# Turning a layer's result on the way out, and moving small maps into a dense loop: a hybrid decoder step on one Trainium2 core

## The chip, the cores and the metric

The kernel runs on one core of one Trainium2 chip. The metric is device time in microseconds of one launch. TensorE multiplies and transposes, VectorE, ScalarE and GpSimd (POOL) do element-wise work, SyncE (SP) issues most transfers. Each engine takes its instructions in program order, and semaphores tie the engines together.

## The reference

One inference step of a two-layer trunk of width 1024 for a prompt of 1024 rows and 8 sample rows (so 1032 rows; 8 full row tiles of 128 and one of 8). The even layer is sparse attention plus a gated unit and ends in an output projection; the odd layer is RWKV-7 time mixing. Between them and at the end stands a layer norm of ALPHA * x + sublayer(x). What the change touches is the end of the even layer and this part of the odd one:

```python
x_prev = concat([shift_prev, x[:-1]]); xx = x_prev - x
xr, xw, xk, xv, xa, xg = (x + xx * mu[j] for j in range(6))
r, k, v, g = xr @ Wr, xk @ Wk, xv @ Wv, xg @ Wg           # 1024 x 1024 each
w_log = -softplus(-(w0 + tanh(xw @ w1) @ w2)) - 0.5        # w1: 1024 x 64, w2: 64 x 1024
decay = exp(-exp(w_log)); a = sigmoid(a0 + (xa @ a1) @ a2) # same shapes
```

Since exp(w_log) is sigmoid(w0 + ...) times exp(-0.5), both low-rank branches end in a sigmoid. Everything is in float32; the profile shows each matmul as two records.

## The kernel before

The program is a chain of stages, each a block with five instruction streams written out by hand, and a barrier between stages. Two matter.

**The even layer's last stage** (`phase_gate_out`, buffers `go_`). Steps s = 0 to 11 are a software pipeline over row tiles t. VectorE normalises the gated unit's rows of tile s, gates tile s-1 and finishes tile s-3: `finish(t)` adds the residual to the projection in PSUM, takes statistics, lets POOL take the power, lets ScalarE normalise (L1172), and applies gain and bias (L1253, L1254); then SP stores the rows of `y` to `x1` in memory (L1030). In step s TensorE does the second half of tile s-2's output projection (`project(s-2, 1)`, L1112, 8 matmuls), the mixing of tile s (L1084), the transposes of the source (L1099) and `project(s-1, 0)`, which waits until tile s-3 has been finished, as it takes over its PSUM bank. ScalarE copies the transposed source. The sample rows' attention (class `SampleAttend`) runs beside it; its value products (L946) stand in steps 6 and 7, ahead of the source transposes.

**The odd layer's first stage** (`phase_rwkv_in`, buffers `ri_`, `od_`). It opens by reading `x1` back, transposing it on TensorE (L1832) and copying it to `ri_xT` (L2183), channels on partitions. For each of six mixes `n` and three pieces of rows q (384, 384 and 264 wide), ScalarE scales the rows by `omu` = 1 - mu (`scale`, L1973) and VectorE adds mu times the rows one place earlier (`shift`, L2171). The order of the mixes is w, a, r, k, v, g. The mixed rows for w and a feed the low-rank inner products (L1844); ScalarE evicts them with tanh (L1980) or a copy (L1981). Then 24 items u (8 channel tiles of 128, three pieces each) make the second maps (L1853), ScalarE evicts them with a sigmoid (L1989), SP stores them to `e` and `a` (L1640), and SP loads them again item by item for the loop (L1623).

**The dense loop** runs over the same 24 items x. TensorE projects r, takes the norm sum of item x-1 (L1882), projects k (both L1860), and does the small products of item x-2 (L1901, L1908). ScalarE evicts, takes two exponentials of the running sum (L2000, L2004) and a root for item x-1 (L2017); root and exponential each need a table load. VectorE scans (L2202), multiplies R (L2210), and then does item x-1: L2215 to L2235, which need the root. After the loop come the mixes for v and g and their projections (L1956). Then follow the state recurrence (`phase_wkv`) and the output stage (`phase_out`), which the change touches only in where buffers lie.

Of the kernel before, what the change touches and what calls it, by code (L numbers as in the profile page):

```python
# [851 lines left out]
class SampleAttend:  # L852


    def __init__(self, nc, g, score_s, lrow, sb, sem, ident, ps, ps_back):
        self.nc, self.g, self.score_s, self.lrow, self.ident = nc, g, score_s, lrow, ident
        self.vc = sb("sb_vc", [P, DB, 2, AW])
        self.alibi = sb("sb_alibi", [DB, H, SKEYS])
# [6 lines left out]
        self.own_in, self.cache_in, self.pt_in = (sem(f"sb_{n}") for n in ("own_in", "cache_in", "pt_in"))  # L865
        self.link_v, self.shifted, self.exped, self.probs, self.tr, self.pT_d, self.pv, self.oT_d, self.back, self.done = (
            sem(f"sb_{n}") for n in ("link", "shifted", "exped", "probs", "tr", "pT_d", "pvd", "oT_d", "back", "done"))

    def loads(self, sp):
        g, s = self.g, self.g["h"][T:TA]  # L870
        sp.dma_start(self.pt[:], g["page_table"]).then_inc(self.pt_in, 16)
        sp.dma_start(self.alibi[:], g["c_alibi_s"]).then_inc(self.own_in, 16)
        sp.dma_start(self.v_s[:], s[:, COL_V:COL_V + AW]).then_inc(self.own_in, 16)
        sp.dma_start(self.ga[:], s[:, COL_GA:COL_GA + AW]).then_inc(self.own_in, 16)

    def pages(self, sp, part):
        if part == 0:
            sp.wait_ge(self.pt_in, 16)
        npool = self.g["cache_v"].shape[0]
        for b in (2 * part, 2 * part + 1):  # L880
            for pg in range(2):
                page = sp.value_load(self.pt[0:1, 2 * b + pg:2 * b + pg + 1], min_val=0, max_val=npool - 1)
                sp.dma_start(self.vc[:, b, pg, :], self.g["cache_v"][bass.ds(page, 1)].rearrange("o p d -> (o p) d")).then_inc(self.cache_in, 16)
# [5 lines left out]
    def logits(self, dve, part):  # L889
# [4 lines left out]
        if part == 0:  # L894
            dve.wait_ge(self.own_in, 16 * 3)
            link(nc.vector.tensor_tensor(lrow[:], lrow[:], self.alibi[:], ALU.add))
# [41 lines left out]
    def values(self, pe, b0):  # L938
        pe.wait_ge(self.pT_d, 1)
        pe.wait_ge(self.cache_in, 16 * 2 * DB)  # L940
        for b in range(b0, b0 + DB // 2):
            for ct in range(4):
                for pg in range(2):

                    k = (b * 4 + ct) * 2
                    last = self.nc.tensor.matmul(self.ps_v[:, k:k + 2], self.vc[:, b, pg, ct * P:(ct + 1) * P], self.pT[:, pg, 2 * ct:2 * ct + 2, b],  # L946
# [15 lines left out]
def phase_gate_out(nc, g, score_s, lrow, x_of):  # L962


    with ExitStack() as c:
# [27 lines left out]
        tr, srcT_d, mm = ([sem(f"{n}{i}") for i in range(2)] for n in ("tr", "srcT_d", "mm"))  # L993
# [4 lines left out]
        LAST = NT  # L998
        tok = lambda ap, t: ap[t * P:t * P + rows(t)]
# [3 lines left out]
        def _(sp):  # L1003
# [8 lines left out]
            def load_src(t):  # L1012
                if t == LAST:
                    return
                if t >= RING:
                    sp.wait_ge(tr[0], t - RING + 1)
# [37 lines left out]
            for s in range(1, NT + 4):  # L1054
                if s + 2 <= LAST:
                    load_uvg(s + 2)
                if s <= 4:
                    side.pages(sp, s - 1)
# [18 lines left out]
        def _(pe):  # L1077
# [8 lines left out]

            def transposes(t, hf):
# [7 lines left out]
                if t:  # L1095
                    pe.wait_ge(srcT_d[hf], t)
# [5 lines left out]
            def project(t, hf):  # L1102
                m, k = rows(t), t % 2
                pe.wait_ge(srcT_d[hf], t + 1)
# [19 lines left out]
            for s in range(NT + 3):  # L1124
                if s == LAST + 2:
                    project(LAST, 0)
                if s >= 2:
                    project(s - 2, 1)
                if s < NT:
                    mixed(s)  # L1130
                if s == 5:
                    side.turn(pe)
                if s in (6, 7):
                    side.values(pe, 4 * (s - 6))
# [11 lines left out]
                elif 3 <= s <= LAST:  # L1146
                    project(s - 1, 0)

        @block.scalar
        def _(act):  # L1150
            def turned(t, hf):
                m = rows(t)
                act.wait_ge(tr[hf], t + 1)
                if t >= 2:
                    act.wait_ge(mm[hf], t - 1)
                nc.scalar.copy(srcT[:, t % 2, hf * 4:hf * 4 + 4, 0:m],
                               ps_t[hf][:].rearrange("p (j n) -> p j n", j=4)[:, :, 0:m]).then_inc(srcT_d[hf], 1)

            turned(0, 0)
            turned(1, 0)  # L1160
            for s in range(NT + 4):
# [6 lines left out]
                if s >= 3:  # L1168
# [6 lines left out]
                if s == LAST + 1:  # L1175
                    turned(LAST, 0)
                if 1 <= s <= LAST + 1:
                    turned(s - 1, 1)
                if 2 <= s < LAST:
                    turned(s, 0)  # L1180

        @block.gpsimd
        def _(pool):
            nc.gpsimd.memset(nhalf[:], -0.5).then_inc(half_d, 1)
            pool.wait_ge(half_d, 1)
# [17 lines left out]
        def _(dve):  # L1203
# [16 lines left out]
            def gate(t):  # L1220
# [3 lines left out]
                if t >= RING:  # L1224
                    dve.wait_ge(tr[1], t - RING + 1)
# [10 lines left out]
            def finish(t):  # L1236
# [5 lines left out]
                if t >= 2:  # L1242
                    dve.wait_ge(stored[k], 16 * (t // 2))
                for half in range(2):
# [38 lines left out]
def phase_out(nc, g, sh):  # L1283
# [5 lines left out]
    with ExitStack() as c:  # L1289
# [4 lines left out]
        srcT = sb("srcT", [P, 2, KD, P])  # L1294
        y = sb("y", [P, 2, D])
        gam, bet = sb("gam", [P, D]), sb("bet", [P, D])
# [26 lines left out]
        def _(sp):  # L1323
# [8 lines left out]
            sp.dma_start(gam[:], g["ln_g"][1].partition_broadcast(P)).then_inc(g_in, 16)  # L1332
            sp.dma_start(bet[:], g["ln_b"][1].partition_broadcast(P)).then_inc(g_in, 16)
# [125 lines left out]
BIG = 13 * QP * QP * CL  # L1459
# [7 lines left out]
class Shared:  # L1467


    def __init__(self, nc, c):  # L1470
        sb = lambda n, s: c.enter_context(nc.sbuf_tensor(n, s, F32))
        self.ident, self.eye, self.mb = sb("od_ident", [P, P]), sb("od_eye", [P, CL]), sb("od_mb", [P, 2, CL])
# [11 lines left out]
        self.src = self.big[:, 4 * one:13 * one].rearrange("p (t d) -> p t d", t=NT + 1)  # L1484
        self.S = self.w[:, 1].rearrange("p k n -> p (k n)").rearrange("p (v k) -> p v k", v=HD)
# [18 lines left out]
def phase_rwkv_in(nc, g, sh):  # L1504


    with ExitStack() as c:
        sb = lambda n, s, d=F32: c.enter_context(nc.sbuf_tensor(f"ri_{n}", s, d))
        sem = phase_semaphores(nc, c, "ri_")
        ident, smp, pcs, w, big = sh.ident, sh.smp, sh.pcs, sh.w, sh.big  # L1510
        same, reset = sb("same", [P, P]), sb("reset", [P, PIECES[0][1]])
        xT = sb("xT", [P, KD, T + 1])
        xs, prv, dS, tS = (sb(n, [P, KD, DB]) for n in ("xs", "prv", "dS", "tS"))
        xm = sb("xm", [P, 2, KD, TA])
        mu, omu = sb("mu", [P, 6, KD]), sb("omu", [P, 6, KD])
# [1343 lines left out]
```

## Time and profile before

| | |
|---|---|
| median of 3 runs | 2185.47 us (2183.77 to 2185.55) |
| the profiled execution: time | 2195.87 us |
| its span | 2193.8 us |
| mean granted TensorE clock | 0.897 |
| TensorE busy | 1832.5 us (84%) |
| VectorE busy | 1243.5 us (57%) |
| ScalarE busy | 582.0 us (27%) |
| POOL busy | 402.5 us (18%) |

The shares are means over stages with different limits, so they say little about one stage. "Busy" for TensorE counts the matmul records; weight loads run beside them and are listed apart. In a timeline an entry gives its start, how long it lasted, the engine, the line, the operation, the number of instructions merged into it and, in brackets, how long the engine had been idle before it and what released it.

### The profile page before, as it was taken

How to read it: one execution, taken by the hardware profiler on the slowest of the kernel's cores; microseconds unless marked ns; L12 is line 12 of the kernel's file. 1: busy time of each engine (PE TensorE's matmuls, PEld its weight loads, DVE VectorE, ACT ScalarE, POOL GpSimd, SP SyncE). 2: the span in 40 equal slices, each digit the busy share in tenths (PEclk: the TensorE clock that was granted, in tenths of full speed). 3: DMA queues.
4: the chain of work that ended last, by engine and by line, in shares of the span. 5: the costliest groups of instructions: out<-in, count | busy, mean ns of one | idle time of the engine just before them, and what ended most of it. 6: DMA issues, size and time to landing. Idle time of an engine off the chain costs nothing. (4 is left out here: it accounts for less than half of the span.)

```text
span 2193.8 us, 30598 instructions
## 1 busy us (share of the span) xinstructions
PE 1832.5 (84%) x11638; PEld 1061.9 (48%) x11638; DVE 1243.5 (57%) x2313; ACT 582.0 (27%) x1163; POOL 402.5 (18%) x376
## 2 busy tenths in 40 slices
PE   8999476899993899799747999977989977764977
PEld 4445234444442687447233666653454445653432
DVE  2000064888998765473467667677544244654287
ACT  0000004500012553121145555562121113432100
POOL 0001110000013554110000333320004222323030
PEclk9999688999996999797876999997989887987989
DMA  4200724212301100831175344434647275766401
GB/s 180 72 34 32 192 92 137 77 39 72 116 34 69 39 21 10 321 116 44 46 149 174 106 123 144 142 128 109 142 128 212 73 178 140 182 148 179 176 29 72
DMA packets 276431, 245.58 MB, mean 112 GB/s; under 512 B 131980, under 2 KB 229164, under 8 KB 276028
## 3 DMA queue, kind: packets, MB, share of 16 engines
q1 hardware_dynamic: 272276, 232.57, 36.0%
q0 software_dynamic: 2976, 9.02, 1.2%
q10 hardware_dynamic: 1040, 2.10, 0.4%
q8 instruction: 92, 1.51, 0.3%
q14 instruction: 47, 0.39, 0.1%
HBM read 161.53 MB, written 86.63 MB: 113 GB/s over the span
## 5 line engine op out<-in xcount | busy, mean ns | idle before, releaser
L1860 PE MATMUL ri_ps<-ri_xm,od_w 128*128 128x384 f32 (+1 forms) x768 | 233.0, 458 | 0.1
L555 PE MATMUL ix_ps<-ix_src,ei_xT 128*128 128x512 f32 x512 | 223.8, 599 | 9.4 <-DMA ix_src<-in_e_w_in 9.4
L1956 PE MATMUL ri_ps<-od_w,ri_xm 128*128 128x512 f32 x512 | 228.4, 609 | 0.0
L186 PE MATMUL ei_ps<-ei_w,ei_xT 128*128 128x512 f32 (+1 forms) x432 | 189.0, 600 | 4.0 <-DMA ei_w<-in_e_w_in 4.0
L1860 PEld LDWEIGHTS ri_ps<-ri_xm,od_w 128*128 128x128 f32 x768 | 145.1, 191 | 73.8 <-issue 2.3
L633 DVE TENSOR_SCALAR_CACHE_REDUCE ix_flags<-score,ix_cand 128x384 bf16<-128x384 f32 (+1 forms) x186 | 163.7, 942 | 12.2 <-DVE ix_cand L650 12.0
L555 PEld LDWEIGHTS ix_ps<-ix_src,ei_xT 128*128 128x128 f32 x512 | 98.0, 192 | 132.7 <-issue 123.0
L1956 PEld LDWEIGHTS ri_ps<-od_w,ri_xm 128*128 128x128 f32 x512 | 100.0, 196 | 125.5 <-issue 125.4
L1112 PE MATMUL go_psm<-go_w,go_srcT 128*128 128x512 f32 (+1 forms) x288 | 135.9, 632 | 4.5 <-DVE go_y L1254 4.2
L186 PEld LDWEIGHTS ei_ps<-ei_w,ei_xT 128*128 128x128 f32 (+1 forms) x432 | 77.8, 181 | 114.4 <-issue 114.4
L199 DVE COPY ei_stage<-ei_ps 128x512 f32<-128x512 f32 (+2 forms) x18 | 10.6, 588 | 196.5 <-PE ei_ps L186 196.5
L770 PE MATMUL at_pss<-at_kz,qT 128*128 128x512 f32 (+3 forms) x192 | 79.9, 528 | 31.5 <-POOL at_kz L722 31.5
L730 POOL TENSOR_TENSOR at_bias<-at_alibi,score 128x128 f32<-128x128 f32 (+7 forms) x64 | 91.9, 1436 | 74.9 <-ACT at_alibi L791 74.3
L1112 PEld LDWEIGHTS go_psm<-go_w,go_srcT 128*128 128x128 f32 (+1 forms) x288 | 54.9, 194 | 79.0 <-issue 76.8
L2413 PE MATMUL wk_i<-od_big 64*64 64x128 f32 (+1 forms) x1024 | 70.2, 353 | 20.6 <-DVE wk_ak L2588 8.4
L361 PE MATMUL sa_psga<-sa_w,ei_xT 128*128 128x512 f32 x128 | 60.3, 635 | 30.7 <-DMA sa_w<-in_e_w_in 30.7
L1382 PE MATMUL co_psm<-od_w,co_srcT 128*128 128x512 f32 (+1 forms) x144 | 68.4, 631 | 17.1 <-DVE co_y L1436 16.9
L840 DVE CUSTOM_DVE_ANT_0 at_s<-at_pss,at_bias 128x128 f32<-128x128 f32 (+7 forms) x64 | 48.4, 756 | 49.1 <-PE at_pss L770 48.8
L2171 DVE SCALAR_TENSOR_TENSOR ri_xm<-ri_xT,ri_mu,ri_xm 128x384 f32<-128x384 f32 (+1 forms) x144 | 70.9, 567 | 6.2 <-ACT ri_xm L1973 5.8
L760 PE MATMUL at_pso<-at_v,at_pT 128*128 128x64 f32 x576 | 73.3, 274 | 0.0
L2269 DVE TENSOR_TENSOR ri_xT<-ri_xT,ri_ps 128x512 f32<-128x512 f32 (+1 forms) x18 | 11.6, 642 | 108.1 <-ACT ri_xT L2089 108.0
L760 PEld LDWEIGHTS at_pso<-at_v,at_pT 128*128 128x128 f32 x576 | 71.9, 197 | 0.3 <-issue 0.2
(329 smaller groups left out, 3010.6 us busy)
## 6 DMA issues: line engine op xcount, KB each, us to landing
ix_src<-in_e_w_in SPq DMA_DIRECT2D x4, 2048.0 KB, 11.1
scratch_h<-ix_stage SPq DMA_DIRECT2D x32, 256.0 KB
od_w<-in_c_w_in SPq DMA_DIRECT2D x16, 512.0 KB, 5.7
od_w<-in_c_w_in SPq DMA_DIRECT2D x4, 2048.0 KB, 8.8
ei_w<-in_e_w_in SPq DMA_DIRECT2D x3, 2048.0 KB, 19.3
scratch_h<-ei_stage POOLq DMA_DIRECT2D x24, 256.0 KB, 2.3
ix_src<-scratch_h SPq DMA_DIRECT2D x3, 2048.0 KB, 9.2
go_uvg<-scratch_h SPq DMA_DIRECT2D x8, 768.0 KB, 10.5
```

The costliest lines, as they stand in the source:

```text
L186: last = nc.tensor.matmul(ps[n % NB][0:rows(t), 0:cw], xT[:, kd, t * P:t * P + rows(t)], rhs, start=(kd == 0), stop=(kd == KD - 1))
L555: last = nc.tensor.matmul(ps[n % NB][:], xT[:, kd, t * P:(t + 1) * P], w_rest[s % 2][:, kd], start=(kd == 0), stop=(kd == KD - 1))
L633: link(nc.vector.tensor_scalar(flags[:, at:at + x.shape[1]], x, s, 0.0, op, ALU.add, accum_out=cnt[:, j:j + 1]), wait=j == NTOP - 1)
L730: nc.gpsimd.tensor_tensor(bias[:, u % 2, 0:n], alibi[:, u % 2, 0:n], score[:, OFF[i]:OFF[i] + n], ALU.add).then_inc(bias_d, 1)
L760: last = nc.tensor.matmul(ps_o[i % 2][:, h * HD:(h + 1) * HD], pT[:, n % 4, j * P:(j + 1) * P], v[:, k0 + j, h * HD:(h + 1) * HD], start=( ...
L770: last = nc.tensor.matmul(ps_s[u % 2][:, s0:s0 + w], qT[:, h // 2, i * P:(i + 1) * P], kz[:, h, s0:s0 + w], start=True, stop=True)
L1112: last = nc.tensor.matmul(ps_m[k][0:m, cs], srcT[:, k, kd, 0:m], w[:, kd, cs], start=(kd == 0), stop=(kd == KD - 1))
L1382: last = nc.tensor.matmul(ps_m[k][0:m, hf * AW:(hf + 1) * AW], srcT[:, k, kd, 0:m], wo[hf][:, kd], start=(kd == 0), stop=(kd == KD - 1))
L1860: last = nc.tensor.matmul(out[:, 0:wd], w[:, ct % 2, kd, i * P:(i + 1) * P], xm[:, i, kd, lo:lo + wd], start=(kd == 0), stop=(kd == KD - 1))
L1956: last = nc.tensor.matmul(out[:], xm[:, j, kd, t * P:(t + 1) * P], w[:, a, kd], start=(kd == 0), stop=(kd == KD - 1))
L2171: nc.vector.scalar_tensor_tensor(xm[:, n % 2, kd, lo:lo + m], xT[:, kd, lo:lo + m], mu[:, MIX[n], kd:kd + 1], xm[:, n % 2, kd, lo:lo + m], ...
L2413: return nc.tensor.matmul(out, lhsT, rhs, start=start, stop=stop, skip_group_check=True)
```

## The change

1. The even layer's last stage turns its own result: TensorE transposes the finished rows of tile s-4 after `project(s-2, 1)`, ScalarE copies them to a shared buffer `rows_T` ahead of the normalisation of tile s-3. The two PSUM banks for transposes are shared by sources and results (`turns`, `count`). The odd layer reads `rows_T` instead of reading and transposing `x1`. To make room, the sample attention's value pages are kept for 4 rows at a time, the ALiBi table shares their buffer, and the second value group moves to the end of step 7.
2. The low-rank inner rows come from unmixed rows: the weights are scaled instead, by 1 - mu and by mu, and the two products, one on the rows and one on the rows a place earlier, are summed in PSUM. Both branches share one matmul of 128 output columns. The mixes w and a go.
3. The second maps move into the dense loop, in one PSUM bank: `low_rank(x+1, 0)` ahead of r and `low_rank(x+1, 1)` ahead of k. They no longer go through memory.
4. The sigmoid becomes 0.5 * tanh(z / 2) + 0.5: ScalarE does the tanh, VectorE one more pass over both branches ahead of the scan.
5. Parameters are loaded as rows and transposed; some buffers of later stages lie in `rows_T`.

```diff
 # phase_gate_out, TensorE
-            for s in range(NT + 3):
+            for s in range(NT + 5):
...
-                if s >= 2:
+                if 2 <= s <= LAST + 2:
                     project(s - 2, 1)
+                if s >= 4:
+                    result(s - 4)
                 if s < NT:
                     mixed(s)
...
-                if s in (6, 7):
-                    side.values(pe, 4 * (s - 6))
+                if s == 6:
+                    side.values(pe, 0)
...
+                if s == 7:
+                    side.values(pe, 4)
+            def result(t):
+                m = rows(t)
+                pe.wait_ge(y_d, t + 1)
+                for hf in range(2):
+                    bank(hf, "y", t)
+                    for j in range(4):
+                        kd = hf * 4 + j
+                        last = nc.tensor.transpose(ps_t[hf][:, j * P:j * P + m], y[0:m, t % 2, kd * P:(kd + 1) * P], ident[0:m, 0:m])
+                    last.then_inc(tr[hf], 1)
 # phase_gate_out, ScalarE
-                if s >= 3:
+                if s >= 4:
+                    result(s - 4)
+                if 3 <= s <= LAST + 3:
                     t = s - 3
+            def result(t):
+                for hf in range(2):
+                    act.wait_ge(tr[hf], count[hf]["y", t])
+                    nc.scalar.copy(rows_T[:, hf * 4:hf * 4 + 4, at:at + m],
+                                   ps_t[hf][:].rearrange("p (j n) -> p j n", j=4)[:, :, 0:m]).then_inc(turned[hf], 1)
 # phase_rwkv_in, TensorE
+            for q in range(2):
                 for kd in range(KD):
+                    for i, (m, at) in enumerate(((w1o, 1), (w1m, 0))):
+                        lo = q * AW + at
+                        last = nc.tensor.matmul(ps[4 + q][:], m[:, kd].rearrange("p i n -> p (i n)"), xT[:, kd, lo:lo + AW], start=(kd == 0 and i == 0), stop=(kd == KD - 1 and i == 1))
+            def low_rank(x, j):
+                ct, q = item(x)
+                lo, wd = PIECES[q]
+                n = 2 * x + j
+                if n:
+                    pe.wait_ge(lo_ev, n)
+                if q == 0 and j == 0:
+                    pe.wait_ge(w2_in[ct % 2], 32 * (ct // 2 + 1))
+                nc.tensor.matmul(ps_lo[:, 0:wd], w2[half(j), ct % 2], hid[half(j), lo:lo + wd], start=True, stop=True).then_inc(lo_mm, 1)
...
                 if x < ITEMS:
+                    if x + 1 < ITEMS:
+                        low_rank(x + 1, 0)
...
                     nc.tensor.matmul(ps_n[:, 0:wd], same[:], sq[:, 0:wd], start=True, stop=True).then_inc(n_mm, 1)
                 if x < ITEMS:
+                    if x + 1 < ITEMS:
+                        low_rank(x + 1, 1)
 # phase_rwkv_in, ScalarE
-                nc.scalar.activation(lst[:, u % 2, i, 0:wd], ps[(2 * u + i) % NB][:, 0:wd], ACT.Sigmoid, bias=cols[:, i, ct:ct + 1])
+                nc.scalar.activation(ea[:, x % 3, j, 0:wd], ps_lo[:, 0:wd], ACT.Tanh, scale=0.5, bias=cols[:, j, ct:ct + 1]).then_inc(lo_ev, 1)
...
                     nc.scalar.activation(em[:, p, 0:n], cs[:, 0:n], ACT.Exp, scale=-DECAY).then_inc(em_d, 1)
+                    if x + 1 < ITEMS:
+                        low_rank(x + 1, 0)
...
                     nc.scalar.copy(r_sb[:, p, 0:wd], ps_r[p][:, 0:wd]).then_inc(r_ev, 1)
+                    if x + 1 < ITEMS:
+                        low_rank(x + 1, 1)
 # phase_rwkv_in, VectorE, ahead of the scan
-                    dve.wait_ge(ea_in[x % 3], 32 * (x // 3 + 1))
+                    dve.wait_ge(lo_ev, 2 * x + 2)
+                    step(nc.vector.tensor_scalar(ea[:, x % 3, :, 0:wd], ea[:, x % 3, :, 0:wd], 0.5, 0.5, ALU.mult, ALU.add), ea_d, x + 1)
```

## Rows read from the trace of the kernel before

**Rows 1.** Busy time by stretch: last stage, opening, dense loop, its tail.

```profile
885.00:1092.70 207.70, 182.54 (x636) 101.75 (x636) 113.61 (x175) 28.99 (x37) 21.00 (x28) 0.86 0.34 125
1092.70:1196.68 103.98, 57.05 (x273) 30.08 (x273) 74.97 (x176) 47.17 (x97) 0.14 (x2) 0.68 0.64 164
...
1196.68:1466.00 269.32, 269.32 (x1371) 180.46 (x1372) 180.78 (x228) 144.42 (x245) 87.53 (x125) 0.99 0.44 137
1466.00:1498.30 32.30, 8.59 (x87) 7.02 (x86) 29.20 (x50) 21.88 (x47) 6.87 (x11) 0.56 0.14 42
```

The columns are the stretch, its length, then busy time and instructions of PE, PEld, DVE, ACT and POOL, the granted TensorE clock, the DMA share and GB/s.

**Rows 2.** Timeline of TensorE in the even layer's last stage.

```profile
937.31 1.04 PE L1099 MATMUL go_pst<-go_ident,go_src 128*128 128x128 f32 x8
940.50 15.67 PE L1112 MATMUL go_psm<-go_w,go_srcT 128*128 128x512 f32 x32 [2.15 <-DVE go_y L1254]
956.01 1.89 PE L1084 MATMUL go_psx<-go_vn,go_wsT 128*128 128x64 f32 x16
...
959.48 13.97 PE L1112 MATMUL go_psm<-go_w,go_srcT 128*128 128x512 f32 x32 [0.70 <-DVE go_y L1254]
...
978.68 15.51 PE L1112 MATMUL go_psm<-go_w,go_srcT 128*128 128x512 f32 x32 [1.39 <-DVE go_y L1254]
...
1025.85 10.37 PE L946 MATMUL go_pss<-go_sb_pT,go_sb_vc 128*128 128x2 f32 x64
...
1067.93 13.90 PE L1112 MATMUL go_psm<-go_w,go_srcT 128*8 128x512 f32 x32
```

**Rows 3.** TensorE alone in two microseconds: busy time, granted clock, DMA share, GB/s.

```profile
942.00:944.00 2.00, 2.00 (x4) 0.50 0.94 274
```

**Rows 4.** Timeline of ScalarE, VectorE and SP at that stage's end.

```profile
1053.62 0.59 ACT L1156 COPY go_srcT<-go_pst 128x512 f32<-128x512 f32 x1 [5.77 <-PE go_pst L1099]
1058.64 1.24 ACT L1172 ACTIVATE go_y<-go_y,go_off,go_rstd 128x1024 f32<-128x1024 f32 x1 [4.44 <-DVE go_off L1251]
...
1061.17 1.22 DVE L1254 TENSOR_TENSOR go_y<-go_y,go_bet 128x1024 f32<-128x1024 f32 x1
...
1081.92 0.68 DVE L1246 SCALAR_TENSOR_TENSOR go_y<-go_res,go_psm 8x512 f32<-8x512 f32 x1 [6.60 <-PE go_psm L1112]
...
1092.69 0.35 SPq L1593 DMA_DIRECT2D od_ident<-c_ident  x1
```

**Rows 5.** Timelines of the odd layer's opening, engine by engine.

```profile
1151.42 2.73 DVE L2166 TENSOR_SCALAR ri_xm<-ri_xT,ri_omu 128x384 f32<-128x384 f32 x8
...
1196.68 17.48 PE L1860 MATMUL ri_ps<-ri_xm,od_w 128*128 128x384 f32 x48
```

**Rows 6.** Timelines of one item in the dense loop.

```profile
1308.48 0.92 PE L1901 MATMUL ri_ps<-od_big 64*64 64x64 f32 x24
...
1310.02 5.41 PE L1860 MATMUL ri_ps<-ri_xm,od_w 128*128 128x384 f32 x16
1315.26 0.81 PE L1882 MATMUL ri_ps<-od_big,ri_same 128*128 128x384 f32 x2
1315.90 5.32 PE L1860 MATMUL ri_ps<-ri_xm,od_w 128*128 128x384 f32 x16
...
1315.96 1.28 ACT L2017 ACT_TABLE_LOAD   x1
1317.25 0.49 ACT L2017 ACTIVATE od_big<-ri_ps 128x384 f32<-128x384 f32 x1
...
1324.95 0.69 DVE L2202 TENSOR_TENSOR_SCAN od_big<-ri_reset,od_big 128x256 f32<-128x256 f32 x1
...
1326.00 0.40 ACT L2004 ACTIVATE od_big<-od_big 128x256 f32<-128x256 f32 x1
```

**Rows 7.** Timelines of ScalarE and TensorE: the tanh, and one item of second maps.

```profile
1145.43 0.47 ACT L1980 ACTIVATE od_big<-ri_ps 64x384 f32<-64x384 f32 x1
...
1165.00 1.05 ACT L1989 ACTIVATE od_big<-ri_ps,ri_cols 128x384 f32<-128x384 f32 x2 [1.78 <-PE ri_ps L1853]
...
1163.27 1.65 PE L1853 MATMUL ri_ps<-od_big 64*128 64x384 f32 x4 [0.28 <-ACT od_big L1989]
```

More of the change, by code:

```diff
@@ L998, in phase_gate_out @@
         LAST = NT
+        turns = [[("src", 0), ("src", 1)], []]
+        for s in range(1, NT + 5):
+            for hf in range(2):
+                if 0 <= s - 4 <= LAST:
+                    turns[hf].append(("y", s - 4))
+                t = s if 2 <= s < LAST else LAST if s == LAST + 1 else None
+                if hf == 0 and t is not None:
+                    turns[0].append(("src", t))
+                if hf == 1 and s - 1 <= LAST:
+                    turns[1].append(("src", s - 1))
+        count = [{item: n + 1 for n, item in enumerate(q)} for q in turns]
         tok = lambda ap, t: ap[t * P:t * P + rows(t)]
@@ L1103, in project @@
                 m, k = rows(t), t % 2
[L1104 removed]
+                pe.wait_ge(turned[hf], count[hf]["src", t])
                 if hf == 0 and t >= 2:
@@ L1845, in _ @@
                 last.then_inc(hid_mm, 1)
+            pe.wait_ge(trc, 3)
+            for kd in range(KD):
+                for i, (m, x) in enumerate(((w1o, xs), (w1m, prv))):
+                    last = nc.tensor.matmul(ps[6][:, 0:DB], m[:, kd].rearrange("p i n -> p (i n)"), x[:, kd], start=(kd == 0 and i == 0), stop=(kd == KD - 1 and i == 1))
+            last.then_inc(hid_mm, 1)
             pe.wait_ge(hid_ev, 6)
-            for u in range(ITEMS):
-                ct, q = item(u)
+            def low_rank(x, j):
+                ct, q = item(x)
@@ L2184, in _ @@
-            dve.wait_ge(trc, NTR)
-            dve.wait_ge(c_in, 16 * NC)
-            dve.wait_ge(zero_d, 2)
-            step(nc.vector.tensor_tensor(dS[:], prv[:], xs[:], ALU.subtract), ready, 1)
-            step(nc.vector.tensor_scalar(omu[:], mu[:], -1.0, 1.0, ALU.mult, ALU.add), ready, 2)
-            step(nc.vector.tensor_scalar(cols[:, 5], cols[:, 3], -1.0, 1.0, ALU.mult, ALU.add), ready, 3)
-            for n, q in order[0:12]:
+                    step(nc.vector.tensor_tensor(tS[:], dS[:], mu[:, MIX[n]].unsqueeze(2).broadcast_to([P, KD, DB]), ALU.mult), smix, 2 * n - 3)
@@ L2191, in _ @@
+            for n, q in order[0:6]:
                 shift(n, q)
-            dve.wait_ge(lo_mm, ITEMS)
+            dve.wait_ge(c_in, 32)
             for x in range(ITEMS + 1):
```

312 lines of the change are left out of this document (147 added, 165 removed).

## The prediction

> **What bounds the kernel now.** I read the busy time by stretch first, then each engine's timeline at the edges of the stretches, then who waits for whom. [Rows 1] hold the four stretches that the change touches. Three answers differ. In the even layer's last stage TensorE is busy 182.5 of 207.7 us, but at three places it waits for a finished row tile, 2.15, 0.70 and 1.39 us [rows 2]. In the opening of the odd layer nothing is full: TensorE is busy 57 of 104 us at a mean clock of 0.68, and VectorE, 75 us, makes the mixed inputs [rows 1]. In the dense loop of 24 items TensorE is busy 269.3 of 269.3 us [rows 1]: whatever is added there is paid, and whatever another engine saves there is not. So I cost each stretch by its own limit: the last stage by the loop TensorE → VectorE → ScalarE → VectorE → TensorE, the opening by its chain to the first dense matmul, the loop by TensorE or by the longest chain that has to close once per item.
>
> **The last stage (adds).** Per tile eight transposes: 1.04 us at full clock [rows 2]. Nine tiles make 9 us. The order costs more. ScalarE now copies result s-4 before it normalises tile s-3, and that copy waits for TensorE's second projection half of step s. So tile s-3 is ready only after the result group: last copy 0.59 and its hand-over, ScalarE 1.24, two VectorE passes 2.5, hand-overs 0.1 [rows 4], 4.4 us in all. TensorE meanwhile has the mix (1.89) and the source transposes (1.04) [rows 2] and then needs just that tile. Each step thus waits about 1.5 us, and where small work and waiting add up the clock falls: the same 32 records take 15.67 us after the 2.15 us wait (13.97 after the 0.70 us one) [rows 2], 1.7 to 1.9 us more: right after that wait the granted clock is 0.50, 1.2 GHz [rows 3]. Walked through in the trace's times:
>
> - step 4: result ends 957.1, tile 1 at 961.5 instead of 959.4: 2.1 late, and the clock falls (1.7);
> - step 5: tile 2 releases TensorE at 982.7 instead of 978.7: 4.0 late; step 6: one group more, 5.1;
> - step 7: group, wait 1.7, clock: 7.4 late at projection 6. The second value group (64 records, 10.37 us [rows 2]) now stands behind it, so VectorE, which reads those values before it finishes tile 5, is later;
> - step 8: tile 5 needs the result group at 1063.7 and 4.4 us: projection 7 starts 14.8 late;
> - step 9: again group, 4.4 us, nothing to fill it: the last tile's projection, 1067.93 in the trace [rows 2], starts 21.5 late;
> - step 10: two us of clock, the group and 4.4 us: the last finish, which began at 1081.92 and led to the next stage at 1092.69 [rows 4], begins 28.5 late. The last 8-row result hides beside its store.
>
> Sum **+28.5**. Four falls of the clock are in it (8 us), so the low end is +20; two more give +33. The cache pages move behind a wait for the first value group, on SP with a store behind them; they have some 30 us, so I take 0. Pages 0 wait for one 2.3 us VectorE pass: 0 too.
>
> **The opening (removes and adds).** The stretch took 104 us: x1 back from memory, 20 transposed tiles, 48 scalings on ScalarE and as many additions on VectorE around the hidden rows, then 24 items of second maps to and from memory, 39 us, where ScalarE needs 1.05 us for two and TensorE 1.65 for the four records [rows 7]. The new chain, from the stage's start: parameter rows landed and turned, `omu` made, 7.6 (nine SP issues of about 0.5 and a landing near 2.4); four scalings of 128x512, 0.7 each by the nearest pass (0.68 [rows 4]), 10.5; 64 records of 512 columns at 0.427 (13.65 for 32), 27.3, plus 2.7 at the low clock; the sample's 32 small records at 0.163 (10.37 for 64 [rows 2]), 5.2; two small evictions, 0.6: 46.3. Two second maps in one bank, each TensorE 1.5 at the low clock and ScalarE 0.7, 4.3, and one more, 1.2: first dense matmul at 51.8 instead of 104.0, **-52**. ScalarE's 32 scalings ahead of q=2 (19.6 us) and VectorE's additions end under the hidden rows: cost 0, and 4 us if the hidden rows ended before 36. Bounds: 44 (no slow clock, rows land at 5) to 60 (weights in 256-byte packets land 8 late). The dense work starts cold in both (48 records in 17.48 us against 15.4) [rows 5].
>
> **The loop (adds).** (a) TensorE. A 384-column product of two records costs 0.64 between its neighbours (1315.26 to 1315.90), the same for 264 columns 0.44 [rows 6]. Per channel tile 2 x (0.64 + 0.64 + 0.44) = 3.44, eight times less the first: +26.2, all paid. Half-height operands are only seen waiting [rows 7]; by 0.41 a record they would cost 33.
>
> (b) The chain. One bank holds all second maps, so TensorE's product (x+1,1) waits for ScalarE's tanh (x+1,0), which stands behind both exponentials of item x, hence behind VectorE's scan. That scan stands behind the products of item x-2, they behind its root, and the root, in ScalarE's queue, now behind tanh (x,1) of the step before. From release to release, 384 columns: TensorE 1.06 (hand-over, weights, 0.81), tanh 0.66, table load 1.30, root 0.51, VectorE from the root's end to the scan 7.2 (1317.74 to 1324.95), the new halving pass 0.71 (0.34 for 384 columns [rows 5], so 0.54 for 768, with its end and wait), scan 0.96, exponentials and tanh 1.47 [rows 6, 7]: 13.9. With the real widths: 11.7, 13.0 and 13.9 for q = 0, 1, 2. TensorE's own work for the same steps is 13.8, 11.7 and 12.2 (two projections of 5.25 or 3.65, the small products 1.54 or 1.08, and the new ones). So q = 1 and 2 wait 1.3 and 1.7 us, 3.0 per channel tile, seven times: +21. Before, nothing of TensorE waited for this item's scan. Loop **+47**; +42 if every link is 0.1 shorter, +26 if the chain never binds, +60 at the dear end of (a) with the clock falling.
>
> (c) SP loses the stores and loads of `e` and `a`, which VectorE's R sometimes waited behind; TensorE waited for none of it: 0. The memset, `c_in` and the aliases of buffers between stages: 0. The tail's VectorE-bound 32 us [rows 1] gains one halving pass: +1.
>
> The Trainium skill, "ScalarE: Activation LUTs", "What ACT_TABLE_LOAD costs", puts a switch of set at about 2.66 us, a 1.28 us load and a drain. Here the load starts at 1315.96 and the root at 1317.25 [rows 6]: 1.28 and no drain. By the page the chain would be 1.4 longer per binding step and the sum 20 us higher; I go by the row. "Table sets" has tanh in exp's set, and by that rule no load is added; the trace agrees so far that the tanh at 1145.43 ran with no load ahead of it [rows 7], the last transcendental before it being an exponential.
>
> **Sum.** 28.5 - 52 + 47 + 1 = +24. The profiled execution took 2195.87 (span 2193.8), 10.4 above the median; 2220 on its scale, **2209.5** on the median's.
>
> **Rivals.**
>
> - A. Held engines cost nothing: ScalarE's queue order binds in neither place, because tile and scan are early enough. Last stage +12 (transposes and the late value group), loop +26: 12 - 52 + 26 + 1 = -13, 2172, **faster**. For it: waits now are only 0.7 to 2.2 us. Against: both waits are in program order, and 4.4 against 2.9 us, 13.9 against 12.2 leave no slack. It decides once 29 of the 37 us are hidden.
> - B. The loop alone stays bound by TensorE: +3, 2189.
> - C. The last stage alone hides its wait: +8, 2194.
> - D. The clock falls in the loop's waits: up to 2 us each, partly inside the next wait, 7 steps of each kind: +8, 2218. For it: 1.39 us with small work around it was enough once (978.68 [rows 2]); against: here dense work is on both sides. The Trainium skill, "TensorE: Matmul & The Clock Gate", "Part 4", says a transpose doesn't count as busy; the fall at 940.50, after two groups of small work, agrees, and by it the inserted groups would cost the same +8 in the last stage.
> - E. Table switches: were tanh outside exp's set, four loads more per item, 5.1 us, 3.9 of it in the chain, 22 times: about +110, 2300. The tanh without a load [rows 7] speaks against it.
> - F. The unmixed rows save less: parameter rows 4 us late and the low clock through half the hidden rows, 13.7 us instead of 2.7: opening -37, sum +39, 2225.
>
> **How the numbers follow.** Forecast as summed 0.52 (own range 2200 to 2220), A 0.11, B 0.11, C 0.07, D 0.12, E 0.02, F 0.05. Slower by over 0.2% (4.4 us, about what a measurement of this kernel can tell): 0.49 of the forecast's 0.52, D, E, F, 0.05 of C and 0.03 of B, 0.76. Same: 0.03 of the forecast, 0.02 of C, 0.04 of B, 0.09. Faster: A and 0.04 of B, 0.15. The range from 2184 to 2228 leaves out A and E and takes in the other cases.
>
> **What would show it.** Right: TensorE idle before project (t,0) in the last stage, released by the y pass, and that stage 25 to 30 us longer; the first projection about 52 us after the stage's start; in the loop TensorE waits released by tanh, 1 to 2 us in two of three items, period 40.6 instead of 33.7 us per channel tile; 23 roots' loads and about 22 exponentials' loads. Wrong: a loop of 296 us with TensorE full (B), last stage +12 (C), loads doubled (E), the clock under 0.95 in the loop (D), hidden rows over 38 us (F).

## The result, and the profile after the change

The changed kernel takes 2210.9 us (2207.66 to 2215.84 in 4 runs); the kernel before took 2185.5 us beside it. The ratio is 1.0112, with a 95% interval from 1.0082 to 1.0142: **18 to 31 us slower**, 25 by the medians. The forecast was 2209.5, and slower had 0.76.

First the windows by stretch of the changed kernel, with the columns of [rows 1]: last stage, opening, dense loop, tail.

```profile
886.60:1116.70 230.10, 193.30 (x708) 111.35 (x708) 113.61 (x175) 36.99 (x55) 20.95 (x27) 0.86 0.32 113
1116.70:1168.23 51.53, 41.04 (x111) 20.12 (x111) 29.42 (x65) 26.66 (x56) 0.11 (x1) 0.76 0.43 85
1168.23:1484.30 316.07, 312.92 (x1465) 193.98 (x1464) 187.34 (x251) 161.39 (x286) 89.23 (x125) 0.99 0.30 89
1484.30:1516.30 32.00, 7.81 (x83) 6.58 (x83) 28.87 (x49) 21.06 (x45) 6.86 (x11) 0.55 0.14 43
```

Against [rows 1] the opening has halved, the loop has grown by 47 us with TensorE busy for 312.92 of 316.07 us, and in the last stage TensorE has 11 us more work in 22 us more time. To compare runs exactly I measured the same stretches from fixed records, for every kernel of this study. "Last stage" begins at the projection that waits 2.15 us (940.50 in [rows 2]) and ends at the next stage's first SP issue; "opening" ends at the first dense product, "loop" at the first product for v and g; "period" is the time of a channel tile's three items in the loop.

| kernel | last stage | opening | loop | period | v, g stage | state recurrence | span |
|---|---|---|---|---|---|---|---|
| before | 152.19 | 103.99 | 301.67 | 34.17 | 278.37 | 246.21 | 2193.8 |
| after | 174.61 | 51.50 | 348.08 | 40.05 | 281.60 | 237.12 | 2206.9 |
| normalise first | 157.56 | 51.46 | 348.13 | 40.05 | 281.60 | 240.28 | 2194.8 |
| tanh first | 174.64 | 51.37 | 344.43 | 39.68 | 281.90 | 240.64 | 2203.7 |
| full rows | 177.92 | 48.57 | 339.94 | 39.32 | 280.62 | 244.98 | 2202.1 |
| sigmoid | 174.79 | 49.90 | 395.73 | 45 to 48 | 280.28 | 241.15 | 2252.8 |
| half the hidden product | 177.97 | 39.15 | 347.44 | 40.05 | 282.14 | 243.24 | 2201.7 |
| values back | 173.82 | 48.63 | 348.23 | 40.05 | 281.74 | 240.82 | 2206.6 |
| first three together | 157.92 | 48.65 | 327.01 | 37.65 | 282.01 | 238.35 | 2163.7 |
| the three, values back | 159.35 | 49.15 | 327.61 | 37.65 | 280.49 | 243.17 | 2174.1 |

After minus before: last stage +22.4, opening -52.5, loop with its tail +46.4, v and g +3.2, state recurrence -9.1, and 2.6 elsewhere: +13.1, the difference of the two spans. The recurrence took 237 to 245 us in the nine profiles of the new code, 241 on average, so much of its -9.1 is how one execution differs from another; with one profile of before, this can't be told exactly. The profiled execution of before lay 10 us above its median, as the prediction noted. Without the recurrence the stretches give +22, near the medians' +25. Stretches that an edit doesn't touch differ between profiles too: the opening took 51.50, 51.46, 51.37 and 48.63 us in the changed kernel and with normalise first, tanh first and values back, which have it alike.

**The last stage after.** TensorE's timeline: start, length, line, records, and in brackets the idle time before and what ended it. L1147 is `project`, L1120 the transposes of the result, L951 the value products.

```profile
942.12 13.97 PE L1147 MATMUL go_psm<-go_w,go_srcT 128*128 128x512 f32 x32 [2.15 <-DVE go_y L1305]
...
961.44 13.97 PE L1147 MATMUL go_psm<-go_w,go_srcT 128*128 128x512 f32 x32 [1.86 <-DVE go_y L1305]
...
980.76 13.97 PE L1147 MATMUL go_psm<-go_w,go_srcT 128*128 128x512 f32 x32 [0.64 <-DVE go_y L1305]
...
1064.10 15.67 PE L1147 MATMUL go_psm<-go_w,go_srcT 128*128 128x512 f32 x32 [3.03 <-DVE go_y L1305]
1085.12 15.44 PE L1147 MATMUL go_psm<-go_w,go_srcT 128*8 128x512 f32 x32 [3.27 <-DVE go_y L1305]
...
1105.97 1.97 PE L1120 MATMUL go_pst<-go_ident,go_y 128*128 128x128 f32 x8 [4.38 <-DVE go_y L1305]
1113.79 1.02 PE L1120 MATMUL go_pst<-go_ident,go_y 8*128 8x8 f32 x8 [5.86 <-DVE go_y L1305]
```

Why it waits 3.03 us at 1064.10 is in the timelines of ScalarE and VectorE: L1203 copies the result, L1221 normalises, L1302 makes the offset that the normalisation needs, L1304 and L1305 are the two passes on `y`.

```profile
1059.23 1.08 ACT L1203 COPY rows_T<-go_pst 128x512 f32<-128x512 f32 x2 [24.54 <-PE go_pst L1120]
1060.19 1.25 ACT L1221 ACTIVATE go_y<-go_y,go_off,go_rstd 128x1024 f32<-128x1024 f32 x1
```

```profile
1055.08 0.16 DVE L1302 SCALAR_TENSOR_TENSOR go_off<-go_mv,go_rstd 128x1 f32<-128x1 f32 x1 [0.66 <-POOL go_rstd L1250]
1061.47 1.23 DVE L1304 TENSOR_TENSOR go_y<-go_y,go_gam 128x1024 f32<-128x1024 f32 x1 [6.24 <-ACT go_y L1221]
```

The offset was there at 1055.24, and ScalarE was idle. It normalised at 1060.19, because the copy ahead of it in its queue waited until 1059.23 for TensorE.

**The opening after.** TensorE's hidden rows (L1865), a second map of three, and the first dense product, 51.50 us after the stage's start at 1116.73:

```profile
1126.66 30.70 PE L1865 MATMUL ri_ps<-rows_T,od_big 128*128 128x512 f32 x64 [2.15 <-DVE od_big L2220]
...
1161.96 1.65 PE L1883 MATMUL ri_ps<-od_big,ri_w 64*128 64x384 f32 x2 [0.46 <-ACT od_big L2013]
...
1168.23 8.07 PE L1889 MATMUL ri_ps<-ri_xm,od_w 128*128 128x384 f32 x16
```

**The loop after.** TensorE at one item: L1883 is a second map, L1889 a projection, L1914 the norm sum.

```profile
1213.69 0.61 PE L1914 MATMUL ri_ps<-od_big,ri_same 128*128 128x264 f32 x2
1214.61 0.91 PE L1883 MATMUL ri_ps<-od_big,ri_w 64*128 64x384 f32 x2 [0.31 <-ACT od_big L2027]
1215.45 5.43 PE L1889 MATMUL ri_ps<-ri_xm,od_w 128*128 128x384 f32 x16
```

The map takes 0.84 us from its start to its neighbour's, where I had 0.64. It waits 0.31 us, in one item of three, where I had 1.3 and 1.7 in two of three.

### The profile page after: what moved, and what is told of

It is laid out like the page before. It is cut to its first block and busy times, and to the rows that moved or that the text cites. A ratio compares the mean times of both kernels' runs of the same rounds, so it can differ in the third digit from the quotient of the medians.

```text
span 2206.9 us, 30452 instructions
## 1 busy us (share of the span) xinstructions
PE 1867.7 (85%) x11639; PEld 1073.8 (49%) x11639; DVE 1202.7 (54%) x2225; ACT 584.9 (27%) x1179; POOL 404.3 (18%) x376
## 5 line engine op out<-in xcount | busy, mean ns | idle before, releaser
L1889 PE MATMUL ri_ps<-ri_xm,od_w 128*128 128x384 f32 (+1 forms) x768 | 237.4, 463 | 0.0
L555 PE MATMUL ix_ps<-ix_src,rows_T 128*128 128x512 f32 x512 | 223.4, 598 | 9.5 <-DMA ix_src<-in_e_w_in 9.5
L1989 PE MATMUL ri_ps<-od_w,ri_xm 128*128 128x512 f32 x512 | 227.4, 607 | 0.0
L186 PE MATMUL ei_ps<-ei_w,rows_T 128*128 128x512 f32 (+1 forms) x432 | 187.9, 597 | 3.9 <-DMA ei_w<-in_e_w_in 3.9
L1889 PEld LDWEIGHTS ri_ps<-ri_xm,od_w 128*128 128x128 f32 x768 | 143.3, 191 | 90.7 <-issue 24.8
L555 PEld LDWEIGHTS ix_ps<-ix_src,rows_T 128*128 128x128 f32 x512 | 97.9, 192 | 132.5 <-issue 122.8
L1989 PEld LDWEIGHTS ri_ps<-od_w,ri_xm 128*128 128x128 f32 x512 | 99.5, 195 | 125.0 <-issue 124.8
L1147 PE MATMUL go_psm<-go_w,go_srcT 128*128 128x512 f32 (+1 forms) x288 | 135.1, 629 | 13.1 <-DVE go_y L1305 12.8
L186 PEld LDWEIGHTS ei_ps<-ei_w,rows_T 128*128 128x128 f32 (+1 forms) x432 | 77.4, 180 | 113.5 <-issue 113.5
L1147 PEld LDWEIGHTS go_psm<-go_w,go_srcT 128*128 128x128 f32 (+1 forms) x288 | 54.0, 191 | 87.1 <-issue 86.7
L2451 PE MATMUL wk_i<-od_big 64*64 64x192 f32 (+1 forms) x1024 | 69.8, 351 | 18.7 <-DVE wk_ak L2626 7.8
L361 PE MATMUL sa_psga<-sa_w,rows_T 128*128 128x512 f32 x128 | 59.1, 625 | 31.0 <-DMA sa_w<-in_e_w_in 31.0
L1431 PE MATMUL co_psm<-od_w,rows_T 128*128 128x512 f32 (+1 forms) x144 | 70.5, 646 | 16.3 <-DVE rows_T L1485 16.3
L801 ACT ACTIVATE at_s<-at_s,at_nmx 128x128 f32<-128x128 f32 (+7 forms) x64 | 49.6, 775 | 78.2 <-DVE at_nmx L843 77.9
L507 POOL TENSOR_TENSOR ix_stage<-ix_stage,ix_sig 128x512 f32<-128x512 f32 (+1 forms) x9 | 11.5, 1287 | 312.4 <-ACT ix_stage L595 312.4
```

What stands on the lines that cost most here:

```text
L186: last = nc.tensor.matmul(ps[n % NB][0:rows(t), 0:cw], xT[:, kd, t * P:t * P + rows(t)], rhs, start=(kd == 0), stop=(kd == KD - 1))
L361: last = nc.tensor.matmul(ps_ga[t % 3][:], xT[:, kd, t * P:(t + 1) * P], w[:, kd], start=(kd == 0), stop=(kd == KD - 1))
L555: last = nc.tensor.matmul(ps[n % NB][:], xT[:, kd, t * P:(t + 1) * P], w_rest[s % 2][:, kd], start=(kd == 0), stop=(kd == KD - 1))
L1147: last = nc.tensor.matmul(ps_m[k][0:m, cs], srcT[:, k, kd, 0:m], w[:, kd, cs], start=(kd == 0), stop=(kd == KD - 1))
L1431: last = nc.tensor.matmul(ps_m[k][0:m, hf * AW:(hf + 1) * AW], srcT[:, k, kd, 0:m], wo[hf][:, kd], start=(kd == 0), stop=(kd == KD - 1))
L1889: last = nc.tensor.matmul(out[:, 0:wd], w[:, ct % 2, kd, i * P:(i + 1) * P], xm[:, i, kd, lo:lo + wd], start=(kd == 0), stop=(kd == KD - 1))
```

## The experiments

Each is the changed kernel with the edit shown, timed against the kernel before.

### Normalise first

```diff
 # phase_gate_out, ScalarE, step s
-                if s >= 4:
-                    result(s - 4)
                 if 3 <= s <= LAST + 3:
...
                     nc.scalar.activation(y[0:m, k], y[0:m, k], ACT.Identity, scale=rstd[0:m, k:k + 1], bias=off[0:m, k:k + 1]).then_inc(norm_d, 1)
+                if s >= 4:
+                    result(s - 4)
```

> Only the order in ScalarE's queue of the even layer's last stage changes: it normalises tile s-3 before it copies result s-4. The changed kernel's last stage is 22.4 us longer than before the change. Theory (the copies hold the normalisation back, and TensorE then waits for the finished tile): 10 to 13 us of that go, the rest (nine groups of transposes, 9 us, and the late value group) stays; the kernel near 2199. Rival (the transposes and the moved value group are the whole cost, the queue order binds nowhere): at most 2 us less, 2209 to 2211. Rival on the other side: the source transposes now wait for the result copies, which come later, and the stage gets longer by 3 us or more.

Measured: 2194.03 us, ratio 1.0022 (1.0006 to 1.0038), so still 1 to 8 us slower than the kernel before; the last stage fell from 174.61 to 157.56, the other stretches to L1989 stayed within 0.1 us. Its ScalarE timeline at the same place (the normalisation is L1219 here), and TensorE's:

```profile
1054.18 1.24 ACT L1219 ACTIVATE go_y<-go_y,go_off,go_rstd 128x1024 f32<-128x1024 f32 x1 [21.34 <-DVE go_off L1302]
1057.80 1.07 ACT L1203 COPY rows_T<-go_pst 128x512 f32<-128x512 f32 x2 [2.38 <-PE go_pst L1120]
```

```profile
1059.48 13.90 PE L1147 MATMUL go_psm<-go_w,go_srcT 128*128 128x512 f32 x32
...
1075.38 13.90 PE L1147 MATMUL go_psm<-go_w,go_srcT 128*8 128x512 f32 x32
```

The normalisation now runs when its offset is there, 3.6 us ahead of the copies. The projections of tiles 7 and 8 wait for no tile and run at full clock. The theory's direction holds and its size was too small: 17.1 of 22.4 us were the queue order, not 10 to 13. I had added 9 us for the transposes and more for the moved values; only 5.4 us are left for both.

### Tanh first

```diff
 # phase_rwkv_in, ScalarE, item x
+                    if x + 1 < ITEMS:
+                        low_rank(x + 1, 0)
                     act.wait_ge(cs_d, x + 1)
...
                     nc.scalar.activation(em[:, p, 0:n], cs[:, 0:n], ACT.Exp, scale=-DECAY).then_inc(em_d, 1)
-                    if x + 1 < ITEMS:
-                        low_rank(x + 1, 0)
```

> In the dense loop ScalarE takes tanh (x+1,0) ahead of item x's first exponential, so that it no longer stands behind VectorE's scan of item x. Theory (a chain of tanh, root and scan holds TensorE in two of three items): TensorE's waits for tanh, about 1.7 us per channel tile with their hand-overs, go; period 38.3 to 38.5 instead of 40.05 us, loop 10 to 13 us shorter, kernel near 2199. Rival (the second maps' own TensorE time is the whole cost, what is idle is noise of the order): period 40 still, 2209 to 2211. Rival: the exponentials stand now behind the second map, the scan's consumers are late, and TensorE waits for its small products instead: period 40 or more with waits released by VectorE.

Measured: 2205.37 us, ratio 1.0066 (1.0050 to 1.0081). The loop fell by 3.65 us, the period from 40.05 to 39.68. In TensorE's timeline no wait is left, at this place or elsewhere in the loop:

```profile
1209.30 0.61 PE L1914 MATMUL ri_ps<-od_big,ri_same 128*128 128x264 f32 x2
1209.84 0.91 PE L1883 MATMUL ri_ps<-od_big,ri_w 64*128 64x384 f32 x2
```

So the chain held TensorE for 0.37 us per channel tile, not for 1.7, and not for the prediction's 3.0. Both numbers of mine were wrong; the period of 39.68 us is TensorE's own work with maps of 64 rows. By the ratios the kernels lie 10 us apart, but the intervals all but touch, and the profiles show 3.65.

### Full rows

```diff
-        w2 = sb("w2", [P, 2, P])
+        w2 = sb("w2", [P, 2, 2, P])       # the other branch's 64 rows are zero
...
-                nc.tensor.matmul(ps_lo[:, 0:wd], w2[half(j), ct % 2], hid[half(j), lo:lo + wd], start=True, stop=True)
+                nc.tensor.matmul(ps_lo[:, 0:wd], w2[:, ct % 2, j], hid[:, lo:lo + wd], start=True, stop=True)
```

> The second maps get weights of 128 rows, with zeros in the other branch's 64, and read all of the hidden rows; same results, same columns. In the changed kernel such a map costs 0.84 us (384 columns) and 0.64 us (264) from its neighbour's start to the next. Theory (a product on 64 rows between products on 128 costs some 0.2 us more than its columns): 0.64 and 0.44; six maps save 1.2 us per channel tile where TensorE binds, but the chain through tanh still holds two of the three items, so that 3 to 10 us come back, kernel 2201 to 2208. Rival (the 0.2 us is a turn between banks or between short groups): 0.84 and 0.64 as now, 2211.

Measured: 2203.39 us, ratio 1.0061 (1.0041 to 1.0080); loop 8.1 us shorter, period 39.32. Its TensorE timeline (lines are two higher: L1885 the map):

```profile
1247.25 0.61 PE L1916 MATMUL ri_ps<-od_big,ri_same 128*128 128x264 f32 x2
1248.65 0.91 PE L1885 MATMUL ri_ps<-od_big,ri_w 128*128 128x384 f32 x2 [0.79 <-ACT od_big L2029]
1249.40 5.32 PE L1891 MATMUL ri_ps<-ri_xm,od_w 128*128 128x384 f32 x16
```

The map costs 0.72 to 0.75 us to its neighbour's start instead of 0.84, and TensorE now waits 0.79 and 0.35 us per channel tile for tanh. The chain is real: in the changed kernel it was only a little longer than TensorE's own time, and a cheaper TensorE uncovers more of it.

### Sigmoid

```diff
-ACT.Tanh, scale=0.5, bias=cols[:, j, ct:ct + 1]
+ACT.Sigmoid, bias=cols[:, j, ct:ct + 1]
 # and VectorE's halving pass and the halving of the bias are left out
```

> The second maps end in a sigmoid on ScalarE again instead of tanh and VectorE's halving pass; nothing else changes. Theory (sigmoid lies in another table set than exp and root): four more table loads per item, 1.28 us each, 5 us of ScalarE per item and about 4 of it in the chain that holds TensorE: loop 85 to 120 us longer, kernel 2295 to 2330. Rival (the loads are hidden, since ScalarE is busy little more than half of the loop): at most 10 us longer. Rival (sigmoid shares a set): 2200 to 2205, without the halving pass.

Measured: 2262.65 us, ratio 1.0337 (1.0316 to 1.0358), loop 47.7 us longer. ScalarE's groups of table loads in the loop, with busy time and the mean of one in nanoseconds, and then a row of the changed kernel, which has only these and 22 ahead of the root (L2062):

```profile
L2027 ACT ACT_TABLE_LOAD x45 | 57.7, 1283 | 0.8
L2041 ACT ACT_TABLE_LOAD x22 | 28.2, 1283 | 0.4
L2049 ACT ACT_TABLE_LOAD x22 | 28.2, 1283 | 0.4
L2062 ACT ACT_TABLE_LOAD x22 | 28.2, 1283 | 0.4
```

```profile
L2041 ACT ACT_TABLE_LOAD x21 | 26.9, 1283 | 0.4
```

111 loads instead of 43 are three more per item, not four: the load ahead of the root had been there. They add 87 us to ScalarE, and 48 reach the end. The theory's kind is right, its size was about twice too big: the other 39 were hidden. The edit also takes VectorE's halving pass out of the chain, and how much that gives back was not measured by itself.

### Half the hidden product

```diff
-                    for i, (m, at) in enumerate(((w1o, 1), (w1m, 0))):
-                        lo = q * AW + at
-                        last = nc.tensor.matmul(ps[4 + q][:], m[:, kd].rearrange("p i n -> p (i n)"), xT[:, kd, lo:lo + AW], start=(kd == 0 and i == 0), stop=(kd == KD - 1 and i == 1))
+                    lo = q * AW + 1
+                    last = nc.tensor.matmul(ps[4 + q][:], w1o[:, kd].rearrange("p i n -> p (i n)"), xT[:, kd, lo:lo + AW], start=(kd == 0), stop=(kd == KD - 1))
```

> The hidden rows of the two low-rank branches are made from the unmixed rows with the weights scaled by 1 - mu alone; the products on the rows one place earlier are left out for the prompt's rows, so 32 of 64 records of 512 columns go (the output is that of a layer without this part). Theory (the opening is this product's chain, and behind it ScalarE's 48 scalings would end 3 to 4 us later than TensorE): 15.4 us of TensorE go, the first dense product comes about 12 us sooner, 39 to 40 us after the stage's start instead of 51.5. Rival (ScalarE's and VectorE's mixing are hidden even then): 15.4 us sooner, 36 us. Rival (mixing already sets the opening's end): at most 5 us sooner.

Measured in one profiled run: the opening took 39.15 us instead of 51.50, 12.35 less, as the theory had it. ScalarE's timeline shows what sets the end then: the 16 scalings run without a gap into the last eviction of hidden rows (L2011, L2012). TensorE's shows its hidden rows (L1864) and the first map (L1882):

```profile
1142.76 6.49 ACT L2004 ACTIVATE ri_xm<-rows_T,ri_omu 128x256 f32<-128x256 f32 x16
1149.28 0.59 ACT L2011 ACTIVATE od_big<-ri_ps 64x512 f32<-64x512 f32 x1
1149.89 0.59 ACT L2012 ACTIVATE od_big<-ri_ps 64x512 f32<-64x512 f32 x1
```

```profile
1127.89 17.02 PE L1864 MATMUL ri_ps<-rows_T,od_big 128*128 128x512 f32 x32 [2.15 <-DVE od_big L2219]
...
1150.93 1.65 PE L1882 MATMUL ri_ps<-od_big,ri_w 64*128 64x384 f32 x2 [2.00 <-ACT od_big L2012]
```

That the 12 us came out is partly luck. The theory took 15.4 us off TensorE, half of 30.70, and gave 3 to 4 back to ScalarE. The hidden rows got 13.68 us shorter (17.02 against 30.70), and the wait ahead of the first map went from 0.46 to 2.00 us: ScalarE's scalings cost 1.5 us here, not 3 to 4.

### Values back

```diff
-                if s == 6:
-                    side.values(pe, 0)
+                if s in (6, 7):
+                    side.values(pe, 4 * (s - 6))
...
-                if s == 7:
-                    side.values(pe, 4)
```

> The changed kernel with only the second value group back at its old place, ahead of the source transposes of step 7. Theory (behind projection 6 it holds back VectorE's finish of tile 5, and the finished tile is what TensorE waits for next): last stage 2 to 5 us shorter, kernel 2206 to 2209. Rival (TensorE does the same work in either order, what is late there is late by ScalarE's queue): within 1 us, 2210 to 2212.

Measured: 2205.78 us, ratio 1.0080 (1.0059 to 1.0101); last stage 173.82, 0.8 less, while executions of the unchanged stage took 174.61 to 177.97. The rival holds: the place of the second value group costs nothing that shows. (It leads by 0.8 us, less than two unchanged stages differ.) The kernel's total says no more, since the interval overlaps that of the change.

### The first three together

The three edits above (normalise first, tanh first, full rows) in one kernel.

> Three edits together: ScalarE normalises tile s-3 ahead of the result copies in the last stage, takes tanh (x+1,0) ahead of the first exponential in the loop, and the second maps read 128 rows with zero padding. Theory (the last stage's 17.1 us come from the queue order alone, and in the loop the chain and the half-height maps are separate costs): last stage from its first waiting projection on 157 to 158 us, period per channel tile 37.9 us instead of 40.05, so 17 us of the loop, 34 us in all; kernel near 2177, ratio to the kernel before 0.994 to 0.998. Rival (once TensorE's maps are cheaper the next link of the chain, scan to scan, holds the loop): period 38.8 or more, 26 us in all or less, kernel 2184 or more, no faster than before the change.

Measured: **2167.1 us, ratio 0.9912 (0.9893 to 0.9930)**, 19 us faster than the kernel before, and faster than the 0.994 to 0.998 that I expected. The last stage lost 16.7 us and the loop 21.1, where the two loop edits alone had lost 3.65 and 8.1: more than their sum, since each alone uncovered the other's limit. From 1144.99 to 1440.00 TensorE is never idle, and at the item shown above its timeline has neither wait nor gap:

```profile
1260.55 0.61 PE L1916 MATMUL ri_ps<-od_big,ri_same 128*128 128x264 f32 x2
1261.00 0.81 PE L1885 MATMUL ri_ps<-od_big,ri_w 128*128 128x384 f32 x2
1261.64 5.32 PE L1891 MATMUL ri_ps<-ri_xm,od_w 128*128 128x384 f32 x16
```

The period is 37.65: 3.48 more than before, where the prediction had 3.44 for six maps. My expectation of 37.9 was 0.25 too long. The two stretches give 37.8 of the 43.2 us between this profiled span and that of the changed kernel; the rest lies in stretches that no edit touched.

### The three, and the values back

> The same three edits, and the second value group stands again ahead of the source transposes of step 7. Theory (its place matters only while the tiles are late, and here they are early): last stage within 1 us of that of the three edits alone, kernel near 2177. Rival (the group keeps VectorE from tile 5): last stage 2 to 4 us shorter, kernel 2173 to 2175.

Measured: 2173.92 us, ratio 0.9929 (0.9911 to 0.9947); last stage 159.35 against 157.92, 1.4 longer where the theory had at most 1. By the intervals, which overlap, the place of the values is worth nothing that shows here either.

## Why the prediction came out

The total was right, and partly by luck. Two errors in the loop cancelled. And the four stretches that the forecast summed to +24 gave +16; the 6 us too many of the last stage stand against 3 us in v and g and 3 elsewhere that the forecast had at nothing. On the scale of the profiled executions the forecast was 2220, and the changed kernel took 2208.9 there, 13 us more than before's 2195.87; by the medians it was 25.

- **Opening, -52: right**, -52.5. The hidden rows took 30.70 us where I had 30.0, the sample's products 4.3 where I had 5.2. ScalarE's scalings are hidden, as forecast: TensorE waited 0.46 us for ScalarE ahead of the first map. That they would cost 4 us once the hidden rows get shorter was too much: with the halved product the wait was 2.00 us, 1.5 more. The same opening took 48.63 us with values back, 3 us less, with its hidden rows in 29.57 us: one profile's opening is known to about 3 us.
- **Last stage, +28.5: the mechanism right, the size 6 too big**, +22.4, at the low end of the bounds. The queue order was 17.1 of it. What was mis-sized is the walk's steps 4 to 6, through the clock: against the 1.6 us by which the changed kernel came later to this stage, the projections of tiles 3, 4 and 5 were 0.3 to 0.5 us late, not 2 to 5. The first three projections shown took 13.97 us each, where before two of them had taken 15.67 and 15.51 [rows 2]; these 3.2 us paid for the first groups and waits. In the runs with full rows and with half the hidden product, where two of the three projections were slow, the stage took 3.3 us more, so about half of the miss may be the clock; that is one execution against another, not an experiment. From the projection of tile 7 on the steps are as predicted: 9.1, 15.6 and 22.4 us late where I had 14.8, 21.5 and 28.5, so 6.5 and 6.8 per step against 6.7 and 7.0.
- **Loop, +47: the sum right, its two terms wrong**, +45.9. Term (a), TensorE's second maps, was set at +26.2 and measured about 42: 5.51 us per channel tile (39.68 less 34.17), and with tanh first, where no chain binds, the loop is 42.8 us longer than before's, its tail included. That is above even the dear end of 33. A map of 64 rows costs 0.34 us more than its columns. The full rows take just that away, and the three edits' loop is 25.3 us longer than before's. Term (b), the chain, was set at +21 and measured 3.65. It had two errors. I set the chain against 37.7 us of TensorE work instead of 39.7, and against that it hardly binds. And it is shorter than I had it: with full rows TensorE's own work is the 37.65 us that I had assumed and the chain binds in two of three items, as forecast, but the period is 39.32. That is 1.67 us of holding per channel tile where I had 3.0, and 12.9 us of the loop (339.94 against 327.01 with tanh first as well) where I had 21. The period of 33.7 us before, which the forecast of 40.6 stood beside, was the loop's 269.3 us through eight; from one channel tile to the next it was 34.17.
- **Tail, +1: right**, +0.5. **v and g, 0: wrong**, +1.9 to +3.8 in all nine profiles. SP's issue of the four stores to `Tt` takes 8.01 us in the changed kernel instead of 5.76, and one read of it 6.86 instead of 3.97, and VectorE's second inversion starts 81.8 us after the stage's first product instead of 77.9; TensorE waits for it. Why the issues take longer was not tried and stays open.
- **Rivals.** A and C (held engines cost nothing) fall: the order on ScalarE alone was worth 17 us. B's TensorE-bound loop is nearly what happened, but at 40 us per channel tile, not at the 37.65 that its +3 rested on. D falls: the loop's clock was 0.99 in both kernels. E falls: no load stands before the tanh. F falls: the opening gave -52.5, not -37.

Of the rules that the prediction gave beside its rows, two need an answer. By the Trainium skill, "ScalarE: Activation LUTs", "What ACT_TABLE_LOAD costs", a switch is a load of 1.28 us and a drain, 2.66 us together; here the loads took 1283 ns each, and in the sigmoid run's timeline one that began at 1243.78 ended at 1245.06 and its sigmoid began at 1245.07, so no drain shows. By the Trainium skill, "TensorE: Matmul & The Clock Gate", "Part 4", a transpose doesn't count as busy, and the prediction took from it that the inserted groups would bring the clock down. They don't always: behind the result groups of tiles 0 and 1 the projections at 961.44 and 980.76 ran in 13.97 us, and with normalise first those of tiles 7 and 8 in 13.90. Where TensorE had been idle 3.03 and 3.27 us ahead of those last two, they took 15.67 and 15.44. But with half the hidden product the same two projections behind the groups of tiles 0 and 1 took 15.67 and 15.65, so that a part of the group in a fall is not excluded.

## What to carry to other kernels

A queue's order has a price of its own: put an operation whose inputs are there, and whose result another engine waits for, ahead of one whose own inputs come later. Look for an engine that sits idle while the inputs of an instruction further back in its queue have long been there. When two costs meet in one loop, price each engine's own work first and set every chain against that, since a chain that is hardly longer than the work costs little (0.37 us per channel tile here), and becomes the bound when the work gets cheaper (1.67). Try such edits together before giving one up: here two gave 3.65 and 8.1 us of the loop alone and 21.1 together.

## What the runs showed of the hardware

**A product on 64 rows among products on 128 costs its neighbour too.** First TensorE's weight loads (PEld) around a map on 64 rows (tanh first), then on 128 (three together); the map's own records start at 1242.87 and 1254.66.

```profile
1242.87 0.29 PEld L1883 LDWEIGHTS ri_ps<-od_big,ri_w 64*128 64x128 f32 x2
1243.70 0.62 PEld L1889 LDWEIGHTS ri_ps<-ri_xm,od_w 128*128 128x128 f32 x3 [0.55 <-issue]
```

```profile
1254.63 0.30 PEld L1885 LDWEIGHTS ri_ps<-od_big,ri_w 128*128 128x128 f32 x2
1255.07 0.83 PEld L1891 LDWEIGHTS ri_ps<-ri_xm,od_w 128*128 128x128 f32 x3
```

Behind the 64-row map the next projection's weights are loaded 0.83 us after the map's start, when its 0.91 us are nearly over; behind the 128-row map they are loaded 0.41 us after it, beneath its second record. With the edge ahead of the map that makes 0.34 us per map (39.68 less 37.65 us, over six maps). The Trainium skill, "TensorE: Matmul & The Clock Gate", "Part 3: Packing small matmuls — row/col tiling", has a weight load overlap a product only where their row groups differ, and names a background weight buffer besides. Here the load of all rows runs beneath a product on all rows and not beneath one on half of them, so in this kernel the trace and the rule on row groups disagree, and the part says nothing of a product of fewer rows between full ones.

**The clock's fall is not the same in each execution.** The last stage before any edit of it took 174.6 to 174.8 us in three of the profiles that left it alone and 177.9 to 178.0 in two. In the longer ones two of the first three projections took 15.4 to 15.7 us instead of 13.97. Here is the one of tile 3 with half the hidden product; it has the place and the wait of the one at 961.44 above:

```profile
959.40 15.67 PE L1147 MATMUL go_psm<-go_w,go_srcT 128*128 128x512 f32 x32 [1.86 <-DVE go_y L1305]
```

In the sigmoid run one of the three was slow (15.59), but the value products behind them took 9.54 us instead of 11.62, and the stage 174.8. The two projections behind waits of 3.03 and 3.27 us took 15.4 to 15.7 us in all five profiles, and the same two without a wait 13.90 in all three that normalise first. So the clock term of a wait of 0.6 to 2.2 us belongs into a range, not into a sum; that of a wait of 3 us came each time.
